# Attention and MLP in one block, and another order around heads 14 and 15

**Profiler page.** The page is one execution under the profiler, slowest core; times in us unless marked ns, Lnnn a source line. Parts: engine busy times, 40 slices in busy tenths (PEclk is TensorE's granted clock), DMA queues, the critical chain, the costliest instruction groups (busy, mean ns, idle before and its releaser), DMA issues. The chain is left out here.

```text
span 480.5 us, 8312 instructions; the slowest of 8 cores (469.2 to 480.5 us)
## 1 busy us (share of the span) xinstructions
PE 452.6 (94%) x3504; PEld 417.8 (87%) x3504; DVE 231.9 (48%) x415; ACT 169.0 (35%) x310; POOL 67.3 (14%) x78
## 2 busy tenths in 40 slices
PE   7799999899999999999999999777969999999997
PEld 6797998899979989879899889465769999999997
DVE  3893585847568576676445854355234111100000
ACT  3956443540472373662632551241223111100000
POOL 3013100002011110119731043100000000000000
PEclk9999999999999999999999999689679999999999
DMA  7954562312640940062133065941197889888700
GB/s 185 312 175 131 178 179 52 125 45 49 150 134 12 247 116 1 7 216 54 60 104 93 2 183 148 272 145 45 65 345 246 297 278 295 300 293 298 236 11 12
DMA packets 22197, 73.23 MB, mean 152 GB/s; under 512 B 3292, under 2 KB 4576, under 8 KB 22160
## 3 DMA queue, kind: packets, MB, share of 16 engines
q1 hardware_dynamic: 17152, 55.71, 36.5%
q0 software_dynamic: 4992, 16.99, 12.2%
q10 hardware_dynamic: 16, 0.00, 0.0%
HBM read 63.60 MB, written 9.09 MB: 151 GB/s over the span
## 5 line engine op out<-in xcount | busy, mean ns | idle before, releaser
L1297 PE MATMUL ps<-sb_w_hi,sb_h_hi 128*128 128x256 f32 (+3 forms) x240 | 68.7, 286 | 1.6 <-ACT sb_v L648 1.6
L1298 PE MATMUL ps<-sb_w_lo,sb_h_hi 128*128 128x256 f32 (+3 forms) x240 | 67.4, 281 | 0.0
L1299 PE MATMUL ps<-sb_w_hi,sb_h_lo 128*128 128x256 f32 (+3 forms) x240 | 67.3, 280 | 0.0
L1297 PE MATMUL ps<-sb_h_hi,sb_w_hi 128*128 128x348 f32 (+1 forms) x192 | 62.6, 326 | 0.0
L1298 PE MATMUL ps<-sb_h_lo,sb_w_hi 128*128 128x348 f32 (+1 forms) x192 | 61.9, 322 | 0.0
L1299 PE MATMUL ps<-sb_h_hi,sb_w_lo 128*128 128x348 f32 (+1 forms) x192 | 61.8, 322 | 0.0
L1722 PE MATMUL ps<-sb_h,sb_late 128*128 128x129 f32 x512 | 57.5, 274 | 0.0
L1739 PE MATMUL ps<-sb_u,sb_late 128*128 128x129 f32 x512 | 57.4, 274 | 0.0
L1722 PEld LDWEIGHTS ps<-sb_h,sb_late 128*128 128x128 f32 x512 | 57.3, 191 | 0.0
L1739 PEld LDWEIGHTS ps<-sb_u,sb_late 128*128 128x128 f32 x512 | 57.3, 191 | 0.0
L1297 PEld LDWEIGHTS ps<-sb_w_hi,sb_h_hi 128*128 128x128 f32 (+1 forms) x240 | 42.2, 176 | 5.0 <-ACT sb_v L648 1.8
(11 more groups left out here) (258 smaller groups left out, 729.9 us busy)
## 6 DMA issues: line engine op xcount, KB each, us to landing
sb_late<-w_late SPq DMA_DIRECT2D x64, 512.0 KB, 5.5
sb_raw<-w_first SPq DMA_DIRECT2D x22, 512.0 KB, 8.5
k_out<-sb_k POOLq DMA_DIRECT2D x8, 520.5 KB
v_out<-sb_v POOLq DMA_DIRECT2D x4, 1024.0 KB, 5.4
sb_raw<-w_late SPq DMA_DIRECT2D x8, 512.0 KB, 3.3
sb_raw<-x_all SPq DMA_DIRECT2D x4, 521.0 KB, 9.3
sb_v<-x_all SPq DMA_DIRECT2D x4, 521.0 KB, 12.1
sb_cache<-w_v SPq DMA_DIRECT2D x1, 528.0 KB, 10.8
```

The costliest lines, as they stand in the source:

```text
L1297: pe.matmul(out, hi[0], hi[1], start=start, stop=False, skip_group_check=True)
L1298: pe.matmul(out, hi[0], lo[1], start=False, stop=False, skip_group_check=True)
L1299: return pe.matmul(out, lo[0], hi[1], start=False, stop=stop, skip_group_check=True)
```

**Old kernel.**

| | before |
|---|---|
| median of 3 runs | 481.42 us |
| the profiled execution: time, and span of its slowest core | 482.19 us, 480.5 us |
| spans of the eight cores | 469.2 to 480.5 us |
| busy: TensorE, VectorE, ScalarE | 452.6, 231.9, 169.0 us |
| mean granted TensorE clock of the slowest core | 0.968 |

**Task.**

```python
def merge(o_sb, o_fx, g_sb, g_fx, w_out):
    o = jnp.concatenate([rms_norm(o_sb.reshape(*lead, W_SB), g_sb),
                         rms_norm(o_fx.reshape(*lead, W_FOX), g_fx)], axis=-1)
    return o @ w_out

def mlp(x, g, w_up, w_down):
    h = rms_norm(x, g)
    return jnp.square(jax.nn.relu(h @ w_up)) @ w_down

x = x + merge(o_sb, o_fx, ...)   # o_fx = softmax(q k + decay) v, heads 8 to 15 here
x = x + mlp(x, norm_mlp, w_up, w_down)
```

**Modification.** There is one block now: each engine goes from its attention program straight to its MLP program. In it, the jobs around heads 14 and 15 have another order, output tiles 6 and 7 come behind the last sum of values, the decoded token's own value is added on VectorE to the weighted sum over pages (whose weights carry the factor 1/denominator now), and the gains of three of four output pairs are applied before the last sum of values is moved.

```diff
-    14: out_jobs(2, 3) + [("dec_own",), ("dec_den",), ("dec_pages",)] + out_jobs(4),
-    15: out_jobs(5, 6, 7),
-    16: [("dec_out", 1)],
+    14: out_jobs(2, 3) + [("dec_own",), ("dec_den",)] + out_jobs(4) + [("dec_pages",)],
+    15: out_jobs(5) + [("dec_out", 1)] + out_jobs(6, 7),
...
# the block
-            attention_phase(nc, d, b, s, Memory(nc, st))
+            attention_buffers(b, Memory(nc, st))
         with ExitStack() as st:
-            mlp_phase(nc, d, b, s, Memory(nc, st))
+            mlp_buffers(b, Memory(nc, st))
+        attention_semaphores(s, m)
+        mlp_semaphores(s, m)
+        constants(nc, d, b, s)
+        with nc.Block() as block:
+            heads_sync(block, d, b, s)
...
# sync queue, behind the late loads
+        mlp_sync(sp, d, b, s)
# ScalarE
         turned_out(14)
+        exponent(15)
         last_turned_out(14)
-        exponent(15)
         values_moved(14)
         turned_out(15)
         last_turned_out(15)
         values_moved(15)
+        act.wait_ge(s["o_summed"], NH)
+        act.wait_ge(s["dve_empty"], emptied(("dec_out", 1)))
+        mlp_scalar(act, b, s)
# VectorE: emptying dec_pages
+                dve.wait_ge(s["picked"], P // TILE + 1)
+                dve.tensor_tensor(x.rearrange("p (h d) -> p h d", d=HD), bank.rearrange("p (h d) -> p h d", d=HD),
+                                  b["pick"][:, :].unsqueeze(2).broadcast_to([P, H_FOX, HD]), ALU.mult).then_inc(done, 1)
+                dve.wait_ge(done, emptied(job))
+                own = x[0:META + 1, :]
+                dve.wait_ge(s["own_value"], 1)
+                dve.tensor_tensor(own, own, flat(own_value(b)[0:META + 1]), ALU.add).then_inc(s["own_value"], 1)
# VectorE: its order
+        own_share()
+        maximum(15)
         turned_out(14)
-        maximum(15)
+        empty(("O", 4))
+        divide(15)
         empty(("dec_pages",))
-        own_share()
-        divide(15)
-        empty(("O", 4))
         sum_values(14)
+        turned_out(15)
         empty(("O", 5))
-        turned_out(15)
+        empty(("dec_out", 1))
+        dve.wait_ge(s["dve_empty"], emptied(("dec_out", 1)))
+        dve.wait_ge(s["o_summed"], NH - 1)
+        for k in range(SB_PAIRS - 1):
+            gained(k)
+        sum_values(15)
+        dve.wait_ge(s["o_summed"], NH)
+        gained(SB_PAIRS - 1)
         empty(("O", 6))
         empty(("O", 7))
-        empty(("dec_out", 1))
-        sum_values(15)
+        mlp_vector(dve, b, s)
# TensorE: dec_out without the matmuls on own_value
-                    if half:
-                        last = pe.matmul(bank[:, SB_PAIRS + a:SB_PAIRS + a + 1], flat(own_value(b))[0:META + 1, cols],
-                                         b["ones"][0:META + 1, 0:1], start=False, stop=True, skip_group_check=True)
# TensorE: its order
-        run(("dec_pages",))
         scores(15)
-        run(("O", 4))
         turn(14, 0)
         turn(14, 1)
-        run(("O", 5))
+        run(("O", 4))
         turn(14, 2)
+        run(("dec_pages",))
         values(14)
-        run(("O", 6))
         turn(15, 0)
         turn(15, 1)
-        run(("O", 7))
+        run(("O", 5))
         turn(15, 2)
+        run(("dec_out", 1))
         values(15)
-        run(("dec_out", 1))
+        run(("O", 6))
+        run(("O", 7))
+        mlp_tensor(pe, b, s)
```

More of the change, by code:

```diff
@@ L340, in decoder, with mlp_buffers, mlp_semaphores, attention_buffers @@
         with ExitStack() as st:
-            attention_phase(nc, d, b, s, Memory(nc, st))
+            attention_buffers(b, Memory(nc, st))
         with ExitStack() as st:
-            mlp_phase(nc, d, b, s, Memory(nc, st))
-def attention_phase(nc, d, b, s, m):
+            mlp_buffers(b, Memory(nc, st))
[4 more added lines that the diff above has]
+            heads_sync(block, d, b, s)
+            heads_pool(block, d, b, s)
+            heads_scalar(block, b, s)
+            heads_vector(block, b, s)
+            heads_tensor(block, b, s)
+def mlp_buffers(b, m):
+    b |= dict(on2=m.buf("on2", SB_PAIRS, NQ), sq=m.buf("sq", SB_PAIRS, NQ), part2=m.buf("part2", NQ), root=m.buf("root", NQ),
+              x1=m.buf("x1", KT, NQ), h2=m.buf("h2", KT, NQ), sq1=m.buf("sq1", KT, NQ), sum1=m.buf("sum1", NQ), r2=m.buf("r2", NQ),
+              u=m.buf("u", FT, NQ), y=m.buf("y", KT, NQ))
+def mlp_semaphores(s, m):
+    names = ("f_sq f_part f_sum f_log f_root f_gained proj rooted added x_scaled x_sq2 x_part x_sum x_log x_root up relu "
+             "squared down scaled y_done y_out").split()
+    s |= {n: m.sem(n) for n in names}
+def attention_buffers(b, m):
     b |= dict(
@@ L366, in attention_phase, with attention_semaphores @@
     b |= dict(o_sq=b["q"][:, 0:SB_PAIRS, :], on=b["q"][:, 0:SB_PAIRS, :])
+def attention_semaphores(s, m):
     names = ("ones built filled copied x_sq x_hi x_lo summed gate_tok gate_proj h_own own_sq own_sum col_sums sums "
@@ L372, in attention_phase @@
              "rows cache_prod after dec_k weighed page_sum picked own_value dec_exp dec_cap dec_log "
-             "dec_sp dec_w own_prod dec_mx dec_e dec_part dec_m dec_f dec_fe o_pages dec_scaled dec_rden new_w").split()
+             "dec_sp dec_w own_prod dec_mx dec_e dec_part dec_m dec_f dec_fe dec_scaled dec_rden new_w").split()
     s |= {n: m.sem(n) for n in names}
[L375 to L381, removed]
 def load_raw(sp, d, b, s, i):
@@ L965, in empty @@
             elif kind == "dec_pages":
-                x3 = cache_slot(b, 0).rearrange("p (h d) -> p h d", d=HD)
-                dve.tensor_tensor(x3, bank.rearrange("p (h d) -> p h d", d=HD), b["pick"][:, :].unsqueeze(2).broadcast_to([P, H_FOX, HD]),
-                                  ALU.mult).then_inc(done, 1)
+                x = cache_slot(b, 0)
+                dve.wait_ge(s["picked"], P // TILE + 1)
[5 more added lines that the diff above has]
+                dve.tensor_tensor(own, own, flat(own_value(b)[0:META + 1]), ALU.add).then_inc(s["own_value"], 1)
             elif kind == "O":
@@ L973, in empty @@
                 half = job[1]
[L974 to L986, removed]
+                dve.tensor_copy(b["o"][:, half * SB_PAIRS:(half + 1) * SB_PAIRS, OWN], bank[:, 0:SB_PAIRS]).then_inc(done, 1)
         def own_share():
@@ L1001, in own_share @@
             dve.wait_ge(s["dec_rden"], 1)
+            dve.tensor_tensor(b["pick"][:, :], b["pick"][:, :], factors[:, 0], ALU.mult).then_inc(s["picked"], 1)
             dve.tensor_scalar(b["new_w"][:, :], factors[:, 1], b["ident"][:, META:META + 1], None, ALU.mult
@@ L1113, in _, with gained @@
         keys_low(0, 1)
+        def gained(k):
+            at = 2 * KT + SB_PAIRS + k
+            dve.tensor_scalar(b["on2"][:, k, :], b["o"][:, SB_PAIRS + k, :], gain[:, at:at + 1], None, ALU.mult
+                              ).then_inc(s["f_gained"], 1)
         def maximum(n):
@@ L1424, in run @@
                 if half:
-                    pe.wait_ge(s["dve_empty"], emptied(("dec_pages",)))
-                    pe.wait_ge(s["own_value"], 1)
+                    pe.wait_ge(s["own_value"], 2)
                 else:
@@ L1597, in _ @@
         run(("dec_den",))
-        run(("dec_pages",))
         scores(15)
-        run(("O", 4))
         turn(14, 0)
         turn(14, 1)
-        run(("O", 5))
+        run(("O", 4))
         turn(14, 2)
+        run(("dec_pages",))
         values(14)
-        run(("O", 6))
         turn(15, 0)
         turn(15, 1)
-        run(("O", 7))
-        turn(15, 2)
-        values(15)
-        run(("dec_out", 1))
-def mlp_phase(nc, d, b, s, m):
-    N_UP, N_DOWN = FT, KT * (FF // D)
-    ps = b["ps"]
[L1619 to L1626, removed]
-    gain = b["gains"]
[L1629 to L1644, removed]
-            for k in range(KT):
[L1646 to L1684, removed]
-            dve.wait_ge(x_sq, KT)
-            dve.tensor_reduce(sum1[:, :], sq1[:, :, :].rearrange("p k t -> p t k"), AX.X, ALU.add).then_inc(x_part, 1)
-            for j in range(FT):
-                dve.wait_ge(relu, j + 1)
-                dve.tensor_tensor(u[:, j, :], u[:, j, :], u[:, j, :], ALU.mult).then_inc(squared, 1)
-            dve.wait_ge(x_root, 1)
-            for k in range(KT):
-                dve.wait_ge(down, (k + 1) * (FF // D))
-                dve.tensor_tensor(y[:, k, :], ps[:, 4 + k % 2, 0:NQ], r2[:, :], ALU.mult).then_inc(scaled, 1)
-                dve.wait_ge(scaled, k + 1)
-                dve.tensor_tensor(y[:, k, :], y[:, k, :], x1[:, k, :], ALU.add).then_inc(y_done, 1)
-        @block.tensor
-        def _(pe):
-            for t in range(KT):
-                item = ("W", KT // 2 + t // 2)
-                raw_ready(pe, s, PLACE[item])
-                w = b["raw"][:, PLACE[item] % RAW, 0:D].rearrange("p (t k n) -> p t k n", t=2, k=SB_PAIRS)
-                if t >= 4:
-                    pe.wait_ge(rooted, t - 3)
-                for k in range(SB_PAIRS):
-                    if t == 0:
-                        pe.wait_ge(o_gained, k + 1)
```

(141 more changed lines are left out.)

**Outcome.** The kernel now needs 3.0% less time.

The changed kernel takes 468.6 us (median of 4 runs, 466.27 to 475.72) against 481.88 us for the kernel before (median of 4 runs now, 480.21 to 489.11). In some executions, and in most of those on the two chips of the experiments, several cores ran at a lower mean granted clock (mostly 0.92 to 0.94 over the span) and took longer; so the ratio of the two kernels, 0.9703 with a 95% interval of 0.9626 to 0.9779, or some 14 us, is taken from executions without that, and "on the same cores" in the experiments compares, core by core, the median spans of those executions in which the core's mean clock was above 0.96, and takes the mean over the cores. The profiled execution took 466.83 us, with a slowest core of 465.1 us; the mean granted clock of that core rose from 0.968 to 0.982.

The account below looks back on a forecast made before the run. TensorE was taken as the bounding engine, waiting and at half clock in the last 25 us before the MLP. Sure terms 3.5 + 4.1 + 1.2 = 8.8 us, clock 3.6: 481.4 - 8.8 - 3.6 = 469.0 us, range 465.5 to 474.0.

Parts of the forecast that it names:

- Waits around head 15: Heads 14 and 15: TensorE's waits for VectorE, 2.79 us and 0.73 us before out tile 5, go; 3.5 us estimated.
- Clock: After the waits TensorE runs at 1.2 GHz; full clock would give back 3.7 and 2.1 us, 3.6 of 5.8 counted.
- Barrier: Before the first projection: 4.07 us wait, as the block cannot end before ten late loads are issued; 4.1 us counted.
- Out tiles 6 and 7: Last handover before the MLP: without the barrier, these two tiles fill what remains of the 4.07 us wait.
- Own value: Decoded token's own value, added on VectorE now, takes away four TensorE matmuls at 0.31 us; 1.2 us less.
- New costs: Last raw weight load issued only after out tile 7, and one more VectorE product; put at nothing to 1 us.
- the way to slower: Last weight load and ten late loads come late, TensorE waits and falls to half clock; near 485 us, slower 0.04.

**Why the prediction came out right, and which of its steps missed.**

The prediction was 469.0 us, the time is 468.6. Its direction, its size and its picture (waits on TensorE and half clock behind them, in the 25 us ahead of the MLP) are what the traces show. Three of its steps missed. It gave TensorE's order as the reason why the waits around head 15 go, and the order of VectorE and ScalarE alone did it. It counted 3.6 of 5.8 us of half clock as one more gain, where all of it came, but for the most part only with the shorter chain on the other engines. And it put the gap ahead of the MLP down to the barrier between the blocks, with two out tiles to fill what remains, where the barrier's removal alone was worth about 2 us. That the sum lies 0.4 us from the median is in part luck: the four executions of the changed kernel lie between 466.3 and 475.7 us.

The main cause, about half of the gain, is the order of VectorE and ScalarE around head 15, which shortened the chain scores, maximum, exponent, division of that head from 9.4 to 4.5 us. VectorE runs its instructions in order: it had stood idle for 5.14 us ahead of the copy of head 14's transposes, in the last 4.1 us of which the decoded token's sum over its pages ("page sum") was ready (from 328.41 to 332.51), and the maximum and the release of the job bank lay behind that copy; on ScalarE, idle for 5.23 us ahead of the last transpose of head 14, the exponent lay behind that transpose, 3.2 us after its input was there. With these two orders changed in the old kernel, and nothing on TensorE, the last sum of values ended 7.9 us earlier and the spans of the cores were 6.3 us shorter in the mean (2.6 to 10.2 us). The Trainium skill, "TensorE: Matmul & The Clock Gate", section "Architectural detail: the array is 16× 32×32, not 1× 128×128", says of ScalarE and VectorE that they "are strict FIFO"; the two idle gaps, of 5.14 and 5.23 us, agree with it.

The other half lies between the last sum of values and the MLP's first up tile: the decode job, the gap and the half clock of the projections. Only parts of it were measured one by one, and no run moved the decode job and the gains in the old kernel alone.

- **Waits around head 15, put at 3.5 us.** The size was right: TensorE stood idle for 4.2 us of this stretch before and for 0.5 us with the new order on VectorE and ScalarE alone, 3.7 us less. The reason was not: the turns of head 14 and out tile 4 still stood behind the page sum on TensorE in that run. The second wait, of 0.73 us, was also misread; it stood ahead of out tile 6, behind the addition of tile 4 on VectorE, not ahead of tile 5.
- **Clock, "full clock would give back 3.7 and 2.1 us", counted at 3.6.** The discount was wrong: with the new order on VectorE and ScalarE alone TensorE was busy for 17.3 us with what had taken 21.6, 4.3 us less, and in the changed kernel the projections take 7.4 us in place of 9.3. But the 3.7 us around head 15 were no term of their own. With matmuls of no use put into the two waits of the old kernel the clock there rose from 0.50 to 1.00, and the last sum of values came only 1.8 us earlier, since TensorE then waited 1.57 us for VectorE ahead of tile 6, in place of 0.73. The spans of the cores did not change (0.1 us more in the mean, from 2.0 less to 1.8 more), as the useless matmuls at the end stuck out. The Trainium skill has it in the same page, Part 1, that the throttled state is the default and that activity releases it; the kernel with these matmuls agrees (1.00 in the projections behind them, half clock without). By that rule alone one would count the full 5.8 us as soon as TensorE is kept busy, and around head 15 the same kernel gave 1.8 of 3.7.
- **Barrier, put at 4.1 us.** The row was read rightly, the barrier waited for the sync queue's ten issues: on every core the first projection started 0.84 to 0.89 us behind their end. But taking the barrier away in the old order left a gap of 1.38 us and the half clock, and the spans of the cores were 2.2 us shorter in the mean. Moving the ten loads behind the barrier left 1.68 us, so the passage between blocks costs 0.3 us. In the new order, with the barrier back and those loads behind it, the stretch is 0.7 us longer than with one block. What closed the rest of the gap and kept the clock up is, by what is left over, that no decode work and no gain but one stands between the last values and the first projection; no run shows this alone.
- **Out tiles 6 and 7, put behind the last values to "fill what remains" of the gap.** They cover 0.9 us: with them ahead of the last values the first projection started at once, three gains being done, and only its last input and the sum of squares were waited for.
- **Own value, 1.2 us.** Near: the last decode job is 8 matmul records in 0.95 us instead of 16 in 2.55 us (346.18 to 348.73), 1.6 us.
- **New costs, nothing to 1 us, and the way to slower, weights that come too late for the projections.** The sum left the costs out, and none shows as a wait: the last raw load is issued only at about 340.7 us, behind tile 7, and TensorE goes through the eight projections with no wait (48 records in 5.52 us behind the first 16 in 1.95).

The account, against 14.8 us from the scores of head 14 to the first up tile (means of four cores): 7.9 us ahead of the last sum of values, forecast 3.5 + 3.7 and cut to about 5.8 by the discount on the clock; 6.9 us in the decode job, the gap and the projections, forecast 4.1 + 1.2 + 1.3 = 6.6. The forecast of 12.4 us lay a little under the measured 14.3 (0.0297 of 481.4; the two medians differ by 13.3).

**What to carry to other kernels.**

Where a bounding engine waits a little and runs at half clock, look for the chain that it will meet at full clock before counting the clock as time: here full clock alone gave 1.8 of 3.7 us, as the half clock had covered a softmax chain on the other engines. In a pipeline of heads, ask for each in-order engine what it is standing in front of and what lies behind that; reordering the two side engines was worth more (6.3 us) than the removal of the barrier (about 2 us). Before a barrier is blamed, see which queue reached it last: if that queue only issues loads for the next stage, the loads can move behind it.

**What the runs showed of the hardware.**

- The passage from one block to the next costs 0.3 us of gap where no queue holds it (1.68 against 1.38 us), and 0.9 to 1.0 us ahead of the first projection where TensorE comes to it without another wait.
- The granted clock can fall with no wait ahead of it: in the old kernel with the new order on VectorE and ScalarE alone, on one of eight cores, TensorE was busy for 5.00 of 5.00 us twice, then ran the decode job, whose matmuls have one column each, and the clock was at 1.2 GHz from the middle of that job (records of 0.56 to 0.59 us in place of 0.38). On the other seven cores those records stayed at 0.38 us, and the first projection, behind a gap of 2.4 to 4.4 us, ran at half clock. In the changed kernel with two blocks, a plain wait of 0.92 to 1.01 us was followed by full clock on all eight cores (7.4 us at 1.00 on core 0). What made the clock fall, the decode job or the gap, no run separates.
- With matmuls of no use in a wait the granted clock behind it was 1.00 where it was 0.50, but they ran at half clock themselves where it had fallen ahead of them (5.49 us for 24 records in place of 2.84 us).
- Ten issues of 512 KB loads in a row on the sync queue took 5.3 to 6.5 us on the eight cores of the kernel before, 0.5 to 0.65 us each, enough to hold a barrier.
